# Layer-normalisation statistics of the convolution on four token runs of 103, spread by f32 matmuls

**Trace summary.** The page is one execution under the profiler, slowest core; times in us unless marked ns, Lnnn a source line. Parts: engine busy times, 40 slices in busy tenths (PEclk is TensorE's granted clock), DMA queues, the critical chain, the costliest instruction groups (busy, mean ns, idle before and its releaser), DMA issues.

```text
span 1010.0 us, 20286 instructions; the slowest of 8 cores (1000.9 to 1010.0 us)
## 1 busy us (share of the span) xinstructions
PE 872.1 (86%) x6812; PEld 499.2 (49%) x6884; DVE 705.3 (70%) x1104; ACT 540.2 (53%) x877; POOL 411.2 (41%) x513
## 2 busy tenths in 40 slices
PE   0279999898666887979997999999999999999984
PEld 0234444345335766864554555555555555555542
DVE  4355475666586588754997877877866866866787
ACT  1023334334358777966666555555555555555764
POOL 3012122132012222300007757766756856754774
PEclk9999999999778899999999999999999999999997
DMA  8996242332355866913412415124214213400223
GB/s 168 168 203 160 71 114 76 81 93 44 105 110 75 127 82 94 122 34 120 142 45 50 66 21 79 27 37 59 32 22 69 38 17 38 63 11 1 84 100 152
DMA packets 58726, 80.78 MB, mean 80 GB/s; under 512 B 6145, under 2 KB 43265, under 8 KB 58626
## 3 DMA queue, kind: packets, MB, share of 16 engines
q0 software_dynamic: 42208, 41.76, 29.0%
q1 hardware_dynamic: 16418, 37.73, 12.3%
HBM read 99.38 MB, written 8.39 MB: 107 GB/s over the span
## 4 chain that ended last, share of the span: by engine, by line
PE 65%; DVE 13%; issue 8%; ACT 8%; DMA 4%; POOL 1%; DVEq 0%; another core or an unknown queue 0%; ACTq 0%; POOLq 0%
PE psbig L707 13%; PE psbig L714 13%; PE psbig L728 13%; PE psbig L516 11%; ACT sb_pT L790 4%; DMA sb_wmS<-w_mod 4%; PE psbig L633 4%; PE psbig L675 3%; PE psbig L601 3%; PE psbig L646 2%; DVE sb_xm L1061 1%; DVE sb_gl L1049 1%; ACT sb_gl L825 1%; PE psbig L557 1%; DVE sb_xm L1023 1%
## 5 line engine op out<-in xcount | busy, mean ns | idle before, releaser
L1140 POOL TENSOR_TENSOR sb_vl<-sb_vl,sb_v 128x410 f32<-128x410 f32 (+3 forms) x114 | 128.2, 1125 | 227.9 <-DVE sb_vl L1055 227.5
L707 PE MATMUL psbig<-sb_h2T,sb_wupg 128*128 128x412 bf16 (+3 forms) x912 | 172.7, 333 | 10.3 <-DVE sb_gl L1052 10.3
L714 PE MATMUL psbig<-sb_h2T,sb_wupv 128*128 128x412 bf16 (+3 forms) x912 | 172.8, 333 | 0.0
L728 PE MATMUL psbig<-sb_wdn,sb_hid 128*128 128x512 bf16 x663 | 158.4, 379 | 7.5 <-POOL sb_hid L1147 2.9
L516 PE MATMUL psbig<-sb_hT,sb_win 128*128 128x512 bf16 (+3 forms) x655 | 132.6, 354 | 15.8 <-DMA sb_win<-w_in 4.0
L1147 POOL TENSOR_TENSOR sb_hid<-sb_sl,sb_vl 128x410 bf16<-128x410 f32 (+3 forms) x114 | 127.4, 1118 | 24.8 <-POOL sb_vl L1140 24.3
L790 ACT ACTIVATE sb_pT<-psbig 128x896 bf16<-128x896 f32 (+1 forms) x136 | 118.1, 904 | 31.4 <-PE psbig L633 29.0
L707 PEld LDWEIGHTS psbig<-sb_h2T,sb_wupg 128*128 128x128 bf16 x912 | 88.3, 98 | 83.2 <-issue 11.6
L825 ACT ACTIVATE sb_gl<-psbig,sb_fcb,sb_fcw 128x410 f32<-128x410 f32 (+3 forms) x114 | 77.0, 676 | 96.9 <-PE psbig L707 96.9
L714 PEld LDWEIGHTS psbig<-sb_h2T,sb_wupv 128*128 128x128 bf16 x912 | 88.8, 99 | 65.5
L1061 DVE TENSOR_TENSOR sb_xm<-psbig,sb_xm 128x1024 f32<-128x1024 f32 x96 | 115.8, 1215 | 1.5 <-PE psbig L728 1.5
(11 more groups left out here) (133 smaller groups left out, 1233.1 us busy)
## 6 DMA issues: line engine op xcount, KB each, us to landing
sb_xt<-x SPq DMA_DIRECT2D x19, 512.0 KB, 4.9
sb_wm<-w_mod POOLq DMA_DIRECT2D x16, 512.0 KB, 6.0
sb_xr<-x SPq DMA_DIRECT2D x16, 512.0 KB, 3.7
out<-sb_xm SPq DMA_DIRECT2D x16, 512.0 KB, 2.7
sb_wdn<-w_down POOLq DMA_DIRECT2D x22, 256.0 KB, 4.5
sb_wupg<-w_up POOLq DMA_DIRECT2D x32, 128.0 KB, 3.1
sb_wupv<-w_up POOLq DMA_DIRECT2D x32, 128.0 KB, 3.1
sb_bst<-btab SPq DMA_DIRECT2D x8, 448.0 KB, 4.9
```

Of the source, the lines that this page charges most:

```text
L707: mm = T.matmul(PS[bg][:, 0:no + 2], wupg[s][:, kc, i * 128:(i + 1) * 128], h2T[:, kc, o0:o0 + no + 2], start=(kc == 0), stop=(kc == 7))
L714: mm = T.matmul(PS[bg + 1][:, 0:no + 2], wupv[s][:, kc, i * 128:(i + 1) * 128], h2T[:, kc, o0:o0 + no + 2], start=(kc == 0), stop=(kc == 7))
L728: mm = T.matmul(PS[b0 + half][:, :], hid[:, i, t * 128:(t + 1) * 128], wdn[s][:, i, half * 512:(half + 1) * 512], start=(i == 0), stop=(i ...
L1140: G.tensor_tensor(vl[k][:, 0:no], vl[k][:, 0:no], v2[k][:, 0:no], ALU.add).then_inc(g_va, 1)
```

**Old kernel.**

| what | us |
| --- | --- |
| median of 3 runs (range) | 1011.84 (1006.66 to 1105.85) |
| the profiled execution | 1011.14 |
| its span, slowest core | 1010.0 |
| busy TensorE / VectorE / ScalarE | 872.1 / 705.3 / 540.2 |
| projections and convolution blocks, about | 75 to 280 |
| first softmax exponential starts | 298.33 |
| attention ends, output projection starts, about | 451 |
| from 500 us on, mostly the MLP | 510 |

**Reference program.**

```python
def layer_norm(x, g, b):
    mu = jnp.mean(xf, axis=-1, keepdims=True)
    xc = xf - mu
    var = jnp.mean(xc * xc, axis=-1, keepdims=True)
    y = xc * lax.rsqrt(var + EPS) * g + b

def conformer_conv(a, g, conv_w, conv_b, ln_g, ln_b):
    u = a * jax.nn.sigmoid(g)                  # GLU
    u = depthwise_conv(u, conv_w, conv_b)      # depthwise, width 31, centred
    u = layer_norm(u, ln_g, ln_b)              # over 512 channels
    return jax.nn.silu(u)
```

**Modification.** Each block's tokens are cut into four runs of 103 (`quarters`; the last one overlaps its neighbour by a few tokens). The sums are made by matmuls with 32 columns of ones, so that run j lands on partitions 32j to 32j+31, and mean, variance and root are worked out at 128 x 103. Two new steps, `convm` and `convb`, spread mean and root back over the 128 partitions: four f32 matmuls each, with a tile `pick` that holds a row of ones at partition 32j, into a projection bank, which ScalarE copies to `mean` or `rsd`. The three Newton steps become one step of the schedule. For the last block the channel steps `convt` are put behind the first two score steps, which wait for the spread root alone. The four new tiles and `pick` lie in the place of `gt2b`, whose load moves to a later step.

```diff
+QW = 103
+def quarters(b):
+    return [min(QW * j, CBLOCKS[b][1] - QW) for j in range(4)]
...
-            if g >= len(GROUPS) - 1 and conv and conv[0] and conv[0][0] in ("convr", "convt"):
-                pops = 3 if conv[0][0] == "convr" else 2
+            if g >= len(GROUPS) - 1 and conv and conv[0] and conv[0][0] in ("convs", "convt"):
+                pops = 2
...
-                    conv += [("conv", b, c) for c in range(4)] + [("convs", b)] + [("convr", b, i) for i in range(3)] + [("convt", b, c) for c in range(4)]
+                    conv += [("conv", b, c) for c in range(4)] + [("convs", b), ("convr", b), ("convm", b), ("convb", b)]
+                    conv += [("convt", b, c) for c in range(4)]
...
-    out += [("qprep", 0), ("qprep", 1), ("qk", 0), ("qk", 1)] + [x for x in conv if x]
+    out += [x for x in conv if x and x[0] != "convt"]
+    out += [("qprep", 0), ("qprep", 1), ("qk", 0), ("qk", 1)] + [x for x in conv if x and x[0] == "convt"]
...
+        lnq = [sb(r, f"lnq{i}", [128, QW], F32) for i in range(4)]
+        pick = sb(r, "pick", [128, 4, 128], F32)
...
...
             # TensorE, convs
-                            mm = T.matmul(ps[:, 0:n], ones[:], src[:, c, 0:n], start=(c == 0), stop=(c == 3))
+                            for j, o in enumerate(quarters(b)):
+                                mm = T.matmul(ps[32 * j:32 * j + 32, 0:QW], ones[:, 0:32], src[:, c, o:o + QW],
+                                              start=(c == 0), stop=(c == 3))
...
+                elif kind in ("convm", "convb"):
+                    b = step[1]
+                    ps, sm, count = proj_bank(step)
+                    q.wait_ge(sm, count)
+                    q.wait_ge(v_w4, 6)
+                    q.wait_ge(v_ln, LN * b + (1 if kind == "convm" else 14))
+                    for j, o in enumerate(quarters(b)):
+                        mm = T.matmul(ps[:, o:o + QW], pick[:, j, :], lnq[0 if kind == "convm" else 1][:], start=True, stop=True)
+                    mm.then_inc(p_mb if kind == "convm" else p_rb, 1)
...
             # TensorE, the first scores
-                        q.wait_ge(v_ln, LN * (NCB - 1) + 3)
+                        q.wait_ge(a_rb, NCB)
...
             # ScalarE
+                elif kind in ("convm", "convb"):
+                    dst, made, done = (mean, p_mb, a_mb) if kind == "convm" else (rsd, p_rb, a_rb)
+                    q.wait_ge(made, b + 1)
+                    q.wait_ge(v_ln, LN * b)
+                    A.copy(dst[:, 0:n], proj_bank(step)[0][:, 0:n]).then_inc(done, 1)
...
             # VectorE, convs and convr: the same operations on lnq tiles
-                    V.tensor_scalar(mean[:, 0:n], proj_bank(("s1", b))[0][:, 0:n], 1.0 / 512, None, ALU.mult).then_inc(v_ln, 1)
+                    V.tensor_scalar(lnq[0][:], proj_bank(("s1", b))[0][:, 0:QW], 1.0 / 512, None, ALU.mult).then_inc(v_ln, 1)
...
-                    V.tensor_tensor(tm[0][:, 0:n], tm[1][:, 0:n], tm[1][:, 0:n], ALU.mult).then_inc(v_ln, 1)
+                        V.tensor_tensor(lnq[2][:], lnq[3][:], lnq[3][:], ALU.mult).then_inc(v_ln, 1)
```

More of the change, by code:

```diff
@@ L307, in build @@
         gt1b = sb(r, "gt1b", [128, D], F32)
+        GT2_LO = (r.cur + 31) // 32 * 32
         gt2b = sb(r, "gt2b", [128, D], F32)
@@ L320, in build @@
         g2T = sb(r, "g2T", [128, 8], F32)
+        r = Region(GT2_LO, GT2_LO + 4096)
+        lnq = [sb(r, f"lnq{i}", [128, QW], F32) for i in range(4)]
+        pick = sb(r, "pick", [128, 4, 128], F32)
         r = Region(Y_END, K_END)
@@ L428, in build @@
             sem("a_" + n) for n in ("c", "cr", "ssq", "q", "sg", "v", "etab")]
+        p_mb, p_rb, a_mb, a_rb = [sem(n) for n in ("p_mb", "p_rb", "a_mb", "a_rb")]
         a_cvb, a_sqb, a_yc, a_ex, a_ssq2, a_std2, a_xn2, a_hh = [
@@ L455, in build @@
                 USES += [("s1",) + step[1:], ("s2",) + step[1:]]
+            elif step[0] in ("convm", "convb"):
+                USES.append(step)
             elif step[0] in ("k", "q", "v", "kc", "vc"):
@@ L463, in emptied @@
                 return v_ln, LN * use[1] + (1 if use[0] == "s1" else 3)
+            if use[0] in ("convm", "convb"):
+                return (a_mb if use[0] == "convm" else a_rb), use[1] + 1
             return {"k": v_k, "q": a_q, "u": v_u, "v": a_v, "kc": v_kc, "vc": v_vc}[use[0]], NTH[use]
@@ L593, in pe @@
                     q.wait_ge(v_mod, 2)
-                    q.wait_ge(v_w4, 1)
+                    q.wait_ge(v_w4, 6)
                     q.wait_ge(d_u4, 128 * (b + 1))
@@ L605, in pe @@
                     b = step[1]
-                    n = CBLOCKS[b][1]
                     for use, made, src, done in ((("s1", b), a_cvb, cvb, p_s1), (("s2", b), a_sqb, sqb, p_s2)):
@@ L778, in act @@
                     A.activation(sqb[:, c, 0:n], ps[:, 0:n], AF.Square, bias=cbT[:, c:c + 1]).then_inc(a_sqb, 1)
+                elif kind in ("convm", "convb"):
+                    b = step[1]
+                    n = CBLOCKS[b][1]
+                    dst, made, done = (mean, p_mb, a_mb) if kind == "convm" else (rsd, p_rb, a_rb)
+                    q.wait_ge(made, b + 1)
+                    q.wait_ge(v_ln, LN * b)
+                    A.copy(dst[:, 0:n], proj_bank(step)[0][:, 0:n]).then_inc(done, 1)
                 elif (kind == "convt" and step[1] < NCB - 1) or kind == "convy":
@@ L871, in dve @@
                     q.wait_ge(d_g, 16)
+                    V.memset(pick[:], 0.0).then_inc(v_w4, 1)
+                    q.wait_ge(v_w4, 1)
+                    for j in range(4):
+                        V.memset(pick[32 * j:32 * j + 1, j, :], 1.0).then_inc(v_w4, 1)
                     V.tensor_tensor(w4[:].rearrange("p a s n -> p (a s) n"), id4[:].unsqueeze(1).broadcast_to([128, 128, 32]),
@@ L935, in dve @@
                 elif kind == "convs":
-                    b = step[1]
-                    n, s0 = CBLOCKS[b][1], LN * b
+                    b, s0 = step[1], LN * step[1]
                     q.wait_ge(p_s1, b + 1)
-                    V.tensor_scalar(mean[:, 0:n], proj_bank(("s1", b))[0][:, 0:n], 1.0 / 512, None, ALU.mult).then_inc(v_ln, 1)
+                    q.wait_ge(a_mb, b)
+                    V.tensor_scalar(lnq[0][:], proj_bank(("s1", b))[0][:, 0:QW], 1.0 / 512, None, ALU.mult).then_inc(v_ln, 1)
@@ L940, in dve @@
                     q.wait_ge(v_ln, s0 + 1)
-                    V.tensor_tensor(rsd[:, 0:n], mean[:, 0:n], mean[:, 0:n], ALU.mult).then_inc(v_ln, 1)
+                    q.wait_ge(a_rb, b)
+                    V.tensor_tensor(lnq[1][:], lnq[0][:], lnq[0][:], ALU.mult).then_inc(v_ln, 1)
                     q.wait_ge(v_ln, s0 + 2)
                     q.wait_ge(p_s2, b + 1)
-                    V.scalar_tensor_tensor(rsd[:, 0:n], proj_bank(("s2", b))[0][:, 0:n], 1.0 / 512, rsd[:, 0:n],
+                    V.scalar_tensor_tensor(lnq[1][:], proj_bank(("s2", b))[0][:, 0:QW], 1.0 / 512, lnq[1][:],
@@ L945, in dve @@
                                            ALU.mult, ALU.subtract).then_inc(v_ln, 1)
                     q.wait_ge(v_ln, s0 + 3)
-                    V.tensor_scalar(rsd[:, 0:n], rsd[:, 0:n], EPS, None, ALU.add).then_inc(v_ln, 1)
+                    V.tensor_scalar(lnq[1][:], lnq[1][:], EPS, None, ALU.add).then_inc(v_ln, 1)
                     q.wait_ge(v_ln, s0 + 4)
-                    q.wait_ge(a_yc, 4 * b)
-                    V.tensor_scalar(tm[1].bitcast(I32)[:, 0:n], rsd.bitcast(I32)[:, 0:n], -0.5, 1597463007.0,
+                    V.tensor_scalar(lnq[3].bitcast(I32)[:], lnq[1].bitcast(I32)[:], -0.5, 1597463007.0,
@@ L951, in dve @@
                                     ALU.mult, ALU.add).then_inc(v_ln, 1)
                 elif kind == "convr":
[L953 to L956, removed]
-                    V.tensor_tensor(tm[0][:, 0:n], tm[1][:, 0:n], tm[1][:, 0:n], ALU.mult).then_inc(v_ln, 1)
-                    q.wait_ge(v_ln, s0 + 1)
-                    V.scalar_tensor_tensor(tm[0][:, 0:n], tm[0][:, 0:n], -0.5, rsd[:, 0:n], ALU.mult, ALU.mult).then_inc(v_ln, 1)
@@ L960, in dve @@
-                    q.wait_ge(v_ln, s0 + 2)
-                    V.scalar_tensor_tensor(root[:, 0:n], tm[0][:, 0:n], 1.5, tm[1][:, 0:n], ALU.add, ALU.mult).then_inc(v_ln, 1)
+                    b = step[1]
+                    for i in range(3):
+                        s0 = LN * b + 5 + 3 * i
+                        root = lnq[1] if i == 2 else lnq[3]
+                        q.wait_ge(v_ln, s0)
+                        V.tensor_tensor(lnq[2][:], lnq[3][:], lnq[3][:], ALU.mult).then_inc(v_ln, 1)
+                        q.wait_ge(v_ln, s0 + 1)
+                        V.scalar_tensor_tensor(lnq[2][:], lnq[2][:], -0.5, lnq[1][:], ALU.mult, ALU.mult).then_inc(v_ln, 1)
+                        q.wait_ge(v_ln, s0 + 2)
+                        V.scalar_tensor_tensor(root[:], lnq[2][:], 1.5, lnq[3][:], ALU.add, ALU.mult).then_inc(v_ln, 1)
@@ L965, in dve @@
                     q.wait_ge(v_ln, LN * b + 14)
+                    q.wait_ge(a_mb, b + 1)
```

(8 more changed lines are left out.)

**Predicted.** TensorE was taken to bound 115 to 252 us, the normalisation's VectorE chain 252 to 299 us. 1011.8 - 8 (stall, first scores) + 5 (f32 matmuls) - 2 (eased evictions) gave about 1007 us, range 998 to 1016.

**Effect.** The edit hardly moved the run time (-0.48%).

The changed kernel takes 1006.4 us (median; 1004.39 to 1073.88), the kernel before, measured beside it, 1011.35 us. In its longest execution the cores of one die ran at a lower granted clock (0.90 against 0.97), and the ratio leaves such executions out. It is 0.9952, 95% interval 0.9931 to 0.9973: about 5 us faster, inside the forecast range and 0.6 us from the forecast. The slowest core's span fell from 1010.0 to 1003.2 us.

What follows compares the result with a forecast made beforehand.

Steps and rivals of the forecast that it cites:

- VectorE time saved brings nothing: From 115 to 252 us, with TensorE busy 130.6 of 137 us, VectorE time saved was claimed to gain nothing.
- The 2 us that I allowed for eased evictions: Where TensorE is full, less VectorE work was to ease evictions and return 2 us.
- TensorE time added there costs its full length: From 115 to 252 us, added f32 matmuls were to cost their whole time: 5 us over three blocks.
- coming out even: Statistics sums in each block: a quarter of the columns but four times as many instructions, so no net cost.
- 5 added, 2 returned: Three blocks where TensorE is full: 5 us added by f32 matmuls, 2 us returned by eased evictions.
- The stall of block 3, 2.5 us less: Convolution block 4's 6.6 us wait for block 3's banks was to shrink by 2.5 us.
- 5.4 us at the first scores: First scores put ahead of the last block's eight channel operations; the softmax exponential was to come 5.4 us earlier.
- The limit that I named: The softmax exponential's gain stops at 5.4 us, since ScalarE must first finish the bias tables, which wait on their DMAs.
- An f32 matmul at 0.215 us: Spread matmuls, eight a block, priced like bf16 matmuls of 410 columns: 0.215 us each, 1.7 us a block.
- 280 ns at 103 elements: Normalisation operations on VectorE, cut from 410 to 103 elements: some 280 ns each, saving about 4 us a block.
- 8 us forecast behind block 3: Gain at the block-3 stall and the first softmax exponential together: 2.5 + 5.4 = 8 us.
- The slower rival: Matmuls at triple price or TensorE waiting before spreads: 5 us a block, tail gain lost, 1019 us; no own chance given.

**Why the prediction was right, and which of its steps were not.**

The time of 1007 us was met (1006.4 measured), and so was the forecast of a small gain. Of the steps that made the sum, one failed outright and one rested on a misreading of the schedule. A gain was counted that couldn't reach the end of the stretch, and two prices and a later start were missed. That the sum came out is in good part luck: its errors cancelled.

**The main cause.** The change gains because it shortens the serial VectorE chain of the normalisation in every block, and it gains little because spreading mean and root back costs more than half of that. Leaving out two of the three Newton steps shortens the chain by the same 4.1 us a block with nothing to spread. It makes the kernel 1.5% faster (ratio 0.9854) and takes 14.7 us from the stretch between the first block's statistics and the first softmax exponential. The change takes 6.7 us from it. Of the 8.0 us between the two, 4.4 come back when three of the four f32 matmuls of each spread are left out, so that three of the four token runs get no mean and root (ratio 0.9907). The remaining 3.6 us are what the last quarter, the copies and hand-overs and the new order of the steps cost, less what the cheaper sums return; this share was not taken apart. The new order alone, at full width, costs 3.5 us in that stretch and is no source of the gain (ratio 1.0047). Ahead of the first statistics the changed kernel also lost 2.5 us. Of these, 1.7 us are the filling of the selector tile, which delays VectorE's work on the second token group (TensorE waits 2.4 us for it on every core, 0.66 before). The rest goes with a granted clock of 0.91 behind that wait on five of the eight cores.

**"VectorE time saved brings nothing", said of 115 to 252 us: wrong.** TensorE was busy 95% of that time, and I read the stretch as full. Its idle was 6.4 us, mostly released by VectorE through ScalarE: a silu waits for the end of the chain, an eviction is queued behind the silu, and TensorE waits for the bank. With one Newton step in place of three, blocks 1 to 3 follow one another in 69.1 us in place of 75.7. The 2 us that I allowed for eased evictions were the right mechanism at less than a third of its size.

**"TensorE time added there costs its full length": near the truth, but the price was wrong on both sides.** Leaving out three quarters of the f32 matmuls saves 3.1 us ahead of block 3, two thirds of their length. In the first of these stretches, where TensorE was never idle, the change costs 1.3 us. I took the sums, made at a quarter of the columns by four times as many instructions, as coming out even; they went from 7.8 to 4.95 us of TensorE time over the five blocks. So these blocks, forecast at 3 us slower (5 added, 2 returned), were 1.9 us faster with the change: the chain's relief gave back more than the spreads took.

**The stall of block 3, 2.5 us less: right for the chain, but the gain didn't reach the end.** From the statistics of block 3 to its first channel operation it took 10.1 us before and 7.8 to 8.7 us after, and TensorE's stall went from 6.6 to 2.9 us. But the exponentials of the bias tables, which stand ahead of the first softmax exponential on ScalarE, began 27.1 us after the statistics of block 3 before and 27.0 us after the change. In the changed kernel they start behind the copy of the last block's mean, for which ScalarE first waits 2.5 us on the spread. With one Newton step and no copy they began at 23.5 us.

**5.4 us at the first scores: the size came, for another reason than mine.** I read the new lines as putting the first scores ahead of the last block's channel operations. They do nothing, as the list that they sort is empty by then, and the scores still come behind all eight. It was the shorter chain that brought the scores forward. The softmax exponential had waited 5.2 us for them behind the last table (mean of the cores) and waits 0.1 us after the change. The limit that I named, the bias tables, is what it then stands behind. From block 3's statistics to the first exponential it took 45.2 us before and 40.4 after, 4.8 us less, where I had summed 8.

**An f32 matmul at 0.215 us: low.** It took 0.28 us over the whole kernel and 0.26 us where four ran back to back, so 2.1 us a block in place of 1.7. For VectorE, 280 ns at 103 elements against 266 measured was good.

So the sum held by cancellation: 8 us forecast behind block 3 against 4.8, 3 us of net loss ahead of it against 1.9 of gain, and 2.5 us of later start that I had not forecast. The slower rival had a slip of its own: with the gain at the scores lost, as it says, its terms give about 1022 us and not 1019.

**What to carry to other kernels.**

A stretch in which an engine is 95% busy still has its other 5%; look at who released those waits, and follow an in-order queue back (TensorE to an eviction, the eviction to the silu ahead of it, the silu to VectorE) before calling time on another engine worthless. Work made narrower by using the partitions better has to be spread again, so price the spread and the longer hand-over against the saving. Here making the chain shorter without spreading, by leaving out two of three Newton steps at the price of a coarser root, was worth more than twice as much in the same stretch, 14.7 against 6.7 us. Two gains in one chain of waits need not add up: behind one of them another path may become the last, as the bias tables did here. And when a change moves steps in a generated schedule, write out the list: a line that sorts an empty list looks like a gain.

**What the runs showed of the hardware.**

- Each f32 matmul of the program stands in the trace as two matmul records with a weight load each (80 records of each for 40 matmuls). In the timeline of the changed kernel, slowest core, the eight loads of one spread take 1.08 us, 0.135 us apiece, and the eight matmul records 1.03 us. The two go at the same pace; which of them sets it was not tested.

```profile
181.54 1.08 PEld L640 LDWEIGHTS psbig<-sb_lnq,sb_pick 128*128 128x128 f32 x8
181.75 1.03 PE L640 MATMUL psbig<-sb_lnq,sb_pick 128*128 128x103 f32 x8
```

- One such load takes 192 ns (median), against 98 to 101 ns for 128x128 in bf16. The Trainium skill, in "TensorE: Matmul & The Clock Gate", section "Weight-path perf modes — Fast Weight Load (FWL) and DoubleRow", says that the fast weight load needs 128 weights and a type other than FP32. The trace agrees: the f32 load takes about twice as long.
- More work on TensorE went with a higher clock. Between 252 and 280 us, on the slowest core of each kernel, the granted clock was 0.82 before and 0.94 after, with TensorE busy 20.2 and 22.6 of 28 us. With one Newton step in place of three, the stretch from block 3's statistics to the first exponential ran at 0.95 where before it ran at 0.81 (core 3).
